# The first scaled tiles are formed while the shift is still summed: one reordering at the start of a two-block transformer kernel

### Which function is being tuned?

```python
c_act = jax.nn.silu(c)
mod = (c_act @ w_ada[l] + b_ada[l])[:, None, :]
shift1, scale1, gate1, shift2, scale2, gate2 = jnp.split(mod, N_MOD, axis=-1)
h = _rmsnorm(x, g_mix[l]) * (1.0 + scale1) + shift1
proj = h @ w_in[l]                       # 1024 x 2816, taken in 11 chunks of 256 columns
...
y_c = _dilated_window(_rope(c_q, cos, sin), _rope(c_k, cos, sin), c_v)
```

### Which lines change?

Three steps change their places in the order, and one wait moves.

1. `gains 0` now needs only vector 1 (the scale), and a new step ("normed", 0), all eight `y_t` tiles, follows it. Both stand ahead of the last three quarters of vector 0 (the shift). `scaled 0` on DVE is left with `w_lo` of chunk 0 and the eight `h_lo`.
2. ACT's `scaled 0` rounds chunk 0 only, not chunks 0 and 1, ahead of the `h_hi` tiles. Since `normed` no longer implies that the shift is there, ACT now waits for it itself.
3. ("angles",) follows ("in", 0) in place of standing ahead of it.

```diff
-         ("ada", 0, 0), ("root", 0), ("mod", 1), ("ada", 0, 1), ("ada", 0, 2), ("ada", 0, 3), ("mod", 0),
-         ("gains", 0), ("scaled", 0), ("angles",)]
-    extra = {1: [("rope", 0), ("rope", 1)], 2: [("rope", 2), ("rope", 3)], 3: [("rope", 4), ("rope", 5), ("w_sp",)],
+         ("ada", 0, 0), ("root", 0), ("mod", 1), ("gains", 0), ("normed", 0), ("ada", 0, 1), ("ada", 0, 2), ("ada", 0, 3), ("mod", 0),
+         ("scaled", 0)]
+    extra = {0: [("angles",)], 1: [("rope", 0), ("rope", 1)], 2: [("rope", 2), ("rope", 3)], 3: [("rope", 4), ("rope", 5), ("w_sp",)],
...
             def scaled(i):
                 if i == 0:
-                    weights_upto(1)
+                    weights_upto(0)
+                    act.wait_ge(*at("dve_read", "mod", 0))
                 for k in range(KT):
                     act.wait_ge(*at("normed", i, k))
...
                 if n == 0:
-                    dve.wait_ge(*at("dve_read", "mod", 0))
+                    dve.wait_ge(*at("dve_read", "mod", 1))
...
+            def all_normed(i):
+                dve.wait_ge(*at("rstd", i))
+                dve.wait_ge(*at("gains", 2 * i))
+                for k in range(KT):
+                    normed(i, k)
+
             def scaled(i):
                 if i == 0:
                     weights_lo_upto(0)
-                dve.wait_ge(*at("rstd", i))
-                dve.wait_ge(*at("gains", 2 * i))
+                else:
+                    dve.wait_ge(*at("rstd", i))
+                    dve.wait_ge(*at("gains", 2 * i))
                 for k in range(KT + 1):
-                    if k < KT:
-                        dve.scalar_tensor_tensor(out=y_t[:, k, :], in0=x_t[:, k, :], scalar=gain[:, i, k:k + 1],
...
+                    if k < KT and i > 0:
+                        normed(i, k)
```

More of the change, by code:

```diff
@@ L970, in root, with normed @@
                 dve.reciprocal(rstd[:, :], rstd[:, :]).then_inc(*mark("rstd", i))
+            def normed(i, k):
+                dve.scalar_tensor_tensor(out=y_t[:, k, :], in0=x_t[:, k, :], scalar=gain[:, i, k:k + 1],
+                                         in1=rstd[:, :], op0=ALU.mult, op1=ALU.mult).then_inc(*mark("normed", i, k))
+            def all_normed(i):
[3 more added lines that the diff above has]
+                    normed(i, k)
             def scaled(i):
@@ L974, in scaled @@
                     weights_lo_upto(0)
-                dve.wait_ge(*at("rstd", i))
-                dve.wait_ge(*at("gains", 2 * i))
+                else:
+                    dve.wait_ge(*at("rstd", i))
+                    dve.wait_ge(*at("gains", 2 * i))
                 for k in range(KT + 1):
-                    if k < KT:
-                        dve.scalar_tensor_tensor(out=y_t[:, k, :], in0=x_t[:, k, :], scalar=gain[:, i, k:k + 1],
-                                                 in1=rstd[:, :], op0=ALU.mult, op1=ALU.mult)\
-                            .then_inc(*mark("normed", i, k))
+                    if k < KT and i > 0:
+                        normed(i, k)
                     if k > 0:
@@ L1405, in _ @@
             steps = {"setup": setup, "rows": columns, "angles": angles, "w_sp": mask_w_sp, "in": take_in, "down": down, "qkv": qkv,
-                     "gla": gla, "mlp_up": mlp_up, "mod": modulation, "gains": gains, "root": root, "scaled": scaled, "rope": rope,
+                     "gla": gla, "mlp_up": mlp_up, "mod": modulation, "gains": gains, "root": root, "normed": all_normed, "scaled": scaled, "rope": rope,
                      "v_norm": v_norm, "gate_mix": gate_mix, "stick_a": stick_a, "stick_b": stick_b,
```

### What did one profiled run look like?

The page is one execution under the profiler, slowest core; times in us unless marked ns, Lnnn a source line. Parts: engine busy times, 40 slices in busy tenths (PEclk is TensorE's granted clock), DMA queues, the critical chain, the costliest instruction groups (busy, mean ns, idle before and its releaser), DMA issues.

```text
span 1033.6 us, 18040 instructions
## 1 busy us (share of the span) xinstructions
PE 949.0 (92%) x7517; PEld 894.1 (87%) x7517; DVE 663.3 (64%) x1035; ACT 507.7 (49%) x719; POOL 2.9 (0%) x6
## 2 busy tenths in 40 slices
PE   5599899889999998979999999997988799999997
PEld 2487777789999997955889999997988789999997
DVE  0754464676767679876585665666885866665564
ACT  3535963545555557446553434435665544434432
POOL 1000000000000000000000000000000000000000
PEclk9799999989999999989999999999999899999999
DMA  9976566455455554310347456544532346456531
GB/s 348 325 239 219 163 235 239 152 180 205 164 204 167 201 189 137 124 51 1 123 132 254 167 178 214 181 147 159 163 123 82 122 133 226 173 172 210 189 123 41
DMA packets 122284, 177.15 MB, mean 171 GB/s; under 512 B 3088, under 2 KB 103996, under 8 KB 122076
## 3 DMA queue, kind: packets, MB, share of 16 engines
q1 hardware_dynamic: 121260, 173.97, 49.7%
q10 hardware_dynamic: 944, 2.03, 0.6%
HBM read 174.68 MB, written 1.05 MB: 170 GB/s over the span
## 4 chain that ended last, share of the span: by engine, by line
PE 72%; DVE 14%; ACT 6%; DMA 5%; issue 3%; SPq 0%; DVEq 0%; ACTq 0%
PE psum L1439 21%; PE psum L1440 21%; PE psum L1441 21%; DVE w_lo L834 3%; DMA raw<-in_w_in_dram 2%; DMA raw<-in_w_ada_dram 2%; PE psum L1727 1%; PE psum L1526 1%; ACT w_hi L485 1%; PE psum L1707 1%; DVE work L873 1%; DMA raw<-in_w_out_dram 1%; ACT h_hi L496 1%; PE psum L1542 1%; PE psum L1771 1%
## 5 line engine op out<-in xcount | busy, mean ns | idle before, releaser
L1439 PE MATMUL psum<-h_hi,w_hi 128*128 128x256 f32 x1384 | 397.0, 287 | 42.1 <-DVE w_lo L834 16.2
L1440 PE MATMUL psum<-h_lo,w_hi 128*128 128x256 f32 x1384 | 392.6, 284 | 0.0
L1441 PE MATMUL psum<-h_hi,w_lo 128*128 128x256 f32 x1384 | 392.3, 283 | 0.0
L485 ACT ACTIVATE w_hi<-raw 128x2048 fp32r<-128x2048 f32 (+1 forms) x139 | 264.7, 1905 | 153.1 <-PE psum L1441 103.6
L834 DVE TENSOR_TENSOR w_lo<-raw,w_hi 128x2048 fp32r<-128x2048 f32 (+1 forms) x139 | 313.0, 2275 | 2.7 <-ACT w_hi L485 2.6
L1439 PEld LDWEIGHTS psum<-h_hi,w_hi 128*128 128x128 f32 x1384 | 267.0, 193 | 51.2 <-issue 32.6
L1440 PEld LDWEIGHTS psum<-h_lo,w_hi 128*128 128x128 f32 x1384 | 267.3, 193 | 0.1
L1441 PEld LDWEIGHTS psum<-h_hi,w_lo 128*128 128x128 f32 x1384 | 267.0, 193 | 0.0
L1439 PE MATMUL psum<-a_hi,w_hi 128*128 128x256 f32 x688 | 192.1, 279 | 0.3 <-DVE w_lo L834 0.2
L1441 PE MATMUL psum<-a_hi,w_lo 128*128 128x256 f32 x688 | 191.8, 279 | 0.0
L1440 PE MATMUL psum<-a_lo,w_hi 128*128 128x256 f32 x688 | 191.8, 279 | 0.0
(11 more groups left out here) (263 smaller groups left out, 870.6 us busy)
## 6 DMA issues: line engine op xcount, KB each, us to landing
raw<-in_mlp_w_in_dram SPq DMA_DIRECT2D x32, 1024.0 KB, 5.4
raw<-in_mlp_w_out_dram SPq DMA_DIRECT2D x32, 1024.0 KB, 6.6
raw<-in_w_ada_dram SPq DMA_DIRECT2D x24, 1024.0 KB, 7.0
raw<-in_w_up_dram SPq DMA_DIRECT2D x22, 1024.0 KB, 5.1
raw<-in_gla_w_in_dram SPq DMA_DIRECT2D x12, 1024.0 KB, 5.6
raw<-in_w_down_dram SPq DMA_DIRECT2D x11, 1024.0 KB, 5.4
raw<-in_w_in_dram SPq DMA_DIRECT2D x10, 1024.0 KB, 7.6
raw<-in_attn_w_qkv_dram SPq DMA_DIRECT2D x6, 1024.0 KB, 5.3
```

The lines of the kernel that those rows point to most:

```text
L485: act.activation(halved(w_hi, m % SPLIT_SLOTS, SPLITS[m]), halved(raw, r % RAW_SLOTS, SPLITS[m]), ACT.Copy).then_inc(*mark("w_hi", m))
L1439: pe.matmul(dst, lhs[0], rhs[0], start=start, stop=False, skip_group_check=True)
L1440: pe.matmul(dst, lhs[0], rhs[1], start=False, stop=False, skip_group_check=True)
L1441: return pe.matmul(dst, lhs[1], rhs[0], start=False, stop=stop, skip_group_check=True)
```

### How fast was the old version?

| | |
|---|---|
| three runs | 1036.0, 1037.59, 1040.18 us (median 1037.59) |
| the profiled execution's own time | 1035.37 us |
| its span, first to last instruction | 1033.6 us |
| mean granted PE clock | 0.972 |
| PE, DVE, ACT busy | 949.0, 663.3, 507.7 us |

### What did the forecast say?

PE, busy for 92% of the span, and its pauses were taken to bound the kernel. Terms of 1.08 + 3.21 + 1.72 = 6.0 us gave 1031.6 by the median; 1031.0 was forecast, range 1027.6 to 1036.0.

### Did it help?

The edit saved 0.63% of the run time.

Five runs of the changed kernel took 1030.27 to 1032.45 us, median 1031.06, against 1037.59 before (five runs by then); the ratio is 0.9937, 95% interval 0.9919 to 0.9955. Measured again later, twelve runs against 27 of the kernel before gave 1030.36 against 1035.74, ratio 0.9942 (0.9921 to 0.9962). The ratios here are the recorded ones; they are not everywhere the quotient of the two medians. The profiled execution took 1030.27 us, 5.1 less than that of before; its span is 1028.4 us and its mean granted clock 0.974.

What follows compares the result with a forecast made beforehand.

Steps and rivals of the forecast that it cites:

- Term A: Start of chunk 0: the first h_lo begins at 36.75, not 37.83, so PE starts sooner: -1.08 us.
- Terms B and C: B: PE's wait between chunks 0 and 1 vanishes, -3.21 us; C: chunk 1 then keeps the full clock, -1.72 us.
- The clock of chunk 0: PE's first pause stays, so chunk 0 starts slow for 4.7 us as before; 0.5 us lost if it rises at 43.1.
- The angles and chunk 2: Moved angles cost zero: sines done by 52.4, first user at 52.7, hidden by 0.3 us even by the latest bound.
- the rival on chunk 2: ACT's wait for chunk 2's landing delays copies and sines, 2.5 us late; gain 3.5 us, 1034.1; chance 0.11.
- SP: Load 13, chunk 3, may be issued at 43.04, 6.5 us sooner, and lands near 50, soon enough.
- Given back: Rival: PE later waits for weights at DMA's pace, so the 6 us become a longer wait: 1037.6; chance 0.12.
- The clock behind 60 us: Rival: shifted pauses behind 60 us bring slow stretches, 1.6 us each; four more falls give 1038.0; chance 0.04.

Runs made afterwards that it cites:

- two_ahead: The changed kernel, but ACT rounds chunks 0 and 1 ahead of the h_hi, as before; median 1032.51 us, ratio 0.9968.
- alternating: The changed kernel with the y_t formed late, in turn with the h_lo, as before; median 1031.75 us, ratio 0.9965.
- halves: The changed kernel with chunk 0's rounding and rest each done in two halves; median 1028.84 us, ratio 0.9933.
- angles_only: The kernel before with only the angles moved, behind chunk 0; median 1031.66 us, ratio 0.9965.
- angles_back_fill: angles_back with six unread matmuls of ones in PE's pause between chunks 0 and 1; median 1030.54 us, ratio 0.9942.
- after_again: The changed kernel itself, measured again beside its variants in twelve runs; median 1030.36 us, ratio 0.9942.
- angles_back_hi: angles_back, but ACT rounds chunk 1 ahead of the sines; median 1030.52 us, ratio 0.9954.
- halves_warm: halves with 7 unread matmuls of ones filling PE's first pause; median 1028.46 us, ratio 0.9924.
- after: The changed kernel as first measured, in five runs; median 1031.06 us, ratio 0.9937.
- angles_back: The changed kernel with the angles put back ahead of chunk 0; median 1034.00 us, ratio 0.9978.
- warm: The changed kernel with 11 unread matmuls of ones in PE's first pause; median 1025.99 us, ratio 0.9902.
- warm_again: The same kernel as warm, measured once more in five runs; median 1024.46 us, ratio 0.9890.
- halves_warm_rest: halves_warm with the 2 MB of later constants loaded behind chunk 3, not ahead of chunk 2; median 1027.57 us, ratio 0.9909.

### Why was the prediction right, step by step?

**Term A** was 1.08. The first `h_lo` stood 37.83 - 32.53 = 5.30 us behind chunk 0's rounding and stands 37.26 - 33.04 = 4.22 behind it (1.09 by PE's first matmul). two_ahead and alternating lose the term each in its own way, so it needs both the early tiles and the shorter rounding; halves shows what stands ahead of the rest of it.

**Terms B and C** were 3.21 and, where 1.72 was put in, 1.66: there is no pause between chunks 0 and 1, and chunk 1 takes 51.62 - 45.93 = 5.69 us in place of 7.35. Both are won by angles_only with a total of 4.85 (4.93 in the sum). angles_back_fill measures C alone: 1.46. The row that the prediction gave for the clock that stays, 43.1 to 49.6, covers some 3 us of work and then the pause itself; the case without a pause is shown by the changed kernel, with PEclk 1.00 from 46.4 to 53.7.

**The clock of chunk 0** is the term that stayed uncertain. Chunk 0's 48 matmuls took 45.93 - 37.88 = 8.05 us, and 8.32 in after_again, where the forecast had 7.93: 0.12 and 0.39 us lost, inside the bound of 0.5 that I named. With that the parts are 1.09 + 3.21 + 1.66 - 0.12 = 5.84, all of the stretch; after_again gave 5.51. The reason of that bound, a clock that rises at 43.1 as before, does not hold. In the ten profiles whose first pause is not filled, PE's timeline has the spacing of the matmuls fall from 0.21 to 0.12 us at 40.5 to 43.8 us, between 3.8 (alternating) and 5.9 us (angles_back_hi) behind the first matmul. Two windows of 40 to 45 us, first alternating, then angles_back_hi:

```profile
40.00:45.00 5.00, 5.00 (x37) 5.00 (x37) 3.43 (x9) 3.84 (x5) 0.00 (x0) 0.80 1.07 372
```

```profile
40.00:45.00 5.00, 5.00 (x31) 5.00 (x31) 4.72 (x12) 1.85 (x3) 0.00 (x0) 0.65 1.07 370
```

So neither 4.7 us nor the moment of the rise is a property of the kernel. Half of a slow stretch is lost, so where PE does not wait for chunk 1 this moves the whole stretch by an estimated 0.5 us either way, and a difference of that size between two rows of the table says nothing by itself.

**The angles and chunk 2** stayed hidden. Chunk 2 was there at 46.72, the sines were done at 51.21 and first used at 53.35, so 2.1 us were to spare and not 0.3. The rival was a real queue, though: it is the wait that shows in halves_warm.

**SP** issued chunk 3 at 43.53, as forecast, but it landed at 52.42 and not near 50; chunk 1's copies waited behind its rounding until 54.24, and nobody waited for them.

**"Given back"** did not happen: the rest took 976.8 us against 976.7, and twelve runs kept 5.4 us by their medians. That the two rests agree to 0.1 us is chance, since the rest varied from 972.6 to 980.3 us over the fourteen profiles.

**The clock behind 60 us** did vary, in both directions, and the two profiles of the changed kernel show it. Ahead of chunk 5, after paused 1.05 us (at 79.14 in its rows above) and after_again 2.46, in its timeline of PE:

```profile
81.14 0.35 PE L1449 MATMUL psum<-h_hi,w_hi 128*128 128x256 f32 x1 [2.46 <-ACT arena L585]
```

The window behind the pause has PEclk 1.00 in after (80 to 84 us, above) and 0.61 in after_again:

```profile
80.60:84.60 4.00, 3.46 (x17) 3.50 (x18) 2.30 (x2) 3.93 (x11) 0.00 (x0) 0.61 0.93 324
```

The rest is 3.5 us longer there with the same instructions, and 3.1 us of it is there by PE's next wait of over 3 us, which ends 62.94 us behind the start of the `ada` quarter in after (at 114.56) and 66.02 us behind it in after_again (at 118.23). The pause itself is the mechanism of the rival on chunk 2, four chunks later: PE waits for copies of chunk 4's results, which stand on ACT behind the rounding of chunk 6, and that waits for its landing, in after and then in after_again:

```profile
76.28 1.91 ACT L485 ACTIVATE w_hi<-raw 128x2048 fp32r<-128x2048 f32 x1 [3.53 <-DMA raw<-in_w_in_dram]
```

```profile
78.28 1.91 ACT L485 ACTIVATE w_hi<-raw 128x2048 fp32r<-128x2048 f32 x1 [5.09 <-DMA raw<-in_w_in_dram]
```

All fourteen profiles have this pause, of 0.99 to 2.74 us, the kernel before too (2.37). So a 6 us gain is read well from the stretch, and from medians of whole runs only to about 2 us: 6.5 and 5.4 in two measurements. That the median came out at 1031.06 where 1031.0 was forecast is luck: the sum itself gave 1031.6 by the median, and a second median of the same kernel was 1030.36.

### What carries over to other kernels?

Ask for each instruction at a pause what stands ahead of it on its own engine, and move that, not the instruction. Ask it on every engine: in the kernel before, the angles held up the rest of chunk 1 on DVE for 3.6 us, though ACT's rounding of it was long done (37.40); with the early tiles they would cost next to nothing on DVE (angles_back_hi) but hold up a rounding on ACT (angles_back). When a pause of PE goes, count the slow clock behind it as well, here half as much again. Where a pause must stay, matmuls that nobody reads can carry the clock over it: 11 of them were worth 2.4 to 2.7 us of the stretch against the changed kernel, and 4.4 us by runs measured side by side (1025.99 against 1030.36).

### What was not expected of the hardware?

The same instructions from 50 us on took 972.6 to 980.3 us over fourteen profiles, and the kernels with filled pauses were not alike in it: 974.3, 972.6 and 974.9 in warm, warm_again and angles_back_fill, but 977.6 and 978.5 in halves_warm and halves_warm_rest. The mean granted clock of warm_again was 0.983, where the others have 0.972 to 0.978, so part of it is the clock in later pauses. Another part is not in the granted clock: PE's unbroken streams ran at one of two paces that differ by about 1%. From 600 to 640 us, all at PEclk 1.00, after ran 346 matmuls and after_again 342:

```profile
600.00:640.00 40.00, 40.00 (x346) 40.00 (x345) 21.87 (x26) 16.03 (x14) 0.00 (x0) 1.00 0.60 205
```

```profile
600.00:640.00 40.00, 40.00 (x342) 40.00 (x341) 23.88 (x26) 16.26 (x14) 0.00 (x0) 1.00 0.53 180
```

From 940 to 1000 us it was after that ran slower (511, where before had 517 and warm 516). What sets the pace is not known.

Why the first three gained 1.5 to 3.8 us more by their runs than by their stretch was not settled. The five profiles with a filled pause all have a short pause ahead of chunk 5 (0.99 to 1.24 us), while seven of the other nine have 1.56 to 2.74 there; but halves_warm and halves_warm_rest are among the five, and no run here fixes where the later pauses fall.
